# Hand-over from the SSD mixer to the first MLP in another order, and one output block split in place of plain fp32

### What is the reference?

```python
def mamba2_mixer(h, conv_buf, ssm_state, w_in, conv_w, conv_b, dt_bias, a_log, d_skip, norm_g, w_out):
    proj = h @ w_in
    ...
    y, h_final = ssd_scan(xs, dt, A, Bm, Cm, h0)
    y = y + xs * d_skip[:, None]
    y = y.reshape(b, l, D_INNER) * jax.nn.silu(z)
    yg = y.astype(jnp.float32).reshape(b, l, SSD_GROUPS, D_INNER // SSD_GROUPS)
    yg = yg * lax.rsqrt(jnp.mean(yg * yg, axis=-1, keepdims=True) + RMS_EPS)
    y = (yg.reshape(b, l, D_INNER) * norm_g).astype(h.dtype)
    return y @ w_out, new_conv, new_ssm

def squared_relu_mlp(h, w_up, w_down):
    a = jax.nn.relu(h @ w_up)
    return (a * a) @ w_down

x = x + mixer(rmsnorm(x, g_mix))
x = x + squared_relu_mlp(rmsnorm(x, g_mlp), w_up, w_down)
```

### What was edited?

- Block 29 is split like the others. It takes a place in the raw ring (block 31 takes its own raw buffer) and a split buffer, which moves the buffers of the blocks behind it by one: block 33 now waits for the products of block 31, and 34 for those of 29.
- GpSimd makes the low parts of 29 and 32, beside that of 33 which it made already. DVE makes those of 31 and 34 in two halves, and TensorE waits for each half by itself.
- ACT loads the square-root table before the last group's squares, and makes the high part of 33 before that group's `y_high` and of 34 right behind it. The squares of the first MLP's norm write to another tile and no longer wait for the state's sum; the first relu does.
- DVE in group 0 makes one block's low part after the time steps (`dt_end`) in place of before them.
- The bias rows lie in partitions 0, 32, 64 and 96, 97; their matmuls read 65 and 128 partitions in place of 33 and 2, and their clears cover all partitions. GpSimd places them after the norm's squares and all of its first three low parts. (These hunks are left out below.)

```diff
@@ -39,8 +39,8 @@
 LANES = (32, 64)
-B_ROWS = (0, 1, 32)
-BIASES = slice(64, 97)
+B_ROWS = (0, 32, 64)
+VG_ROW = 96
 PROMPT_CORES = (0, 2, 4, 6)
 SAMPLE_CORES = (1, 3, 5, 7)
@@ -53,7 +53,7 @@
-EXTRA = ((29,), (36, 45, 54), (39, 48) + tuple(range(57, 120, 8)), (40, 49, 58))
+EXTRA = ((31,), (36, 45, 54), (39, 48) + tuple(range(57, 120, 8)), (40, 49, 58))
 W_IN = BUFS * GROUPS
 W_OUT = 8
@@ -104,7 +104,6 @@
 O_RELEASES = [what for what in PROJ_RELEASES if what[0] == "o"]
-WHOLE = PROJ_ORDER.index(("o", 3, 0))
 SPARE = PROJ_ORDER.index(("o", 2, 1))
@@ -122,15 +121,14 @@
     released = [PROJ_ORDER.index(what) for what in PROJ_RELEASES]
-    released.remove(WHOLE)
-    n = b - (b > WHOLE) - (BUFS if b < SPARE else BUFS + 1)
-    before = released[n] if n < len(released) else n + 1
+    n = b - (BUFS if b < SPARE else BUFS + 1)
+    before = released[n] if n < len(released) else n
     return split_buffer(before)[0], before
-    return b + 1 - (b > WHOLE)
+    return b + 1
@@ -154,7 +152,9 @@
-POOL_LOWS = (B_MLP0 + 1, B_CM + 1, B_MLP1 + 1)
+POOL_LOWS = (o_block(3, 0), B_MLP0, B_MLP0 + 1, B_CM + 1, B_MLP1 + 1)
+HALVED = (o_block(2, 1), B_MLP0 + 2)
...
@@ -547,6 +554,8 @@
             pool.dma_start(conv_out, conv_rows[:, :, :]).then_inc(conv_stored, 16)
+            make_low(o_block(3, 0))
+            make_low(B_MLP0)
             make_low(B_MLP0 + 1)
             pool.wait_ge(st_add, GROUPS)
...
@@ -596,6 +606,13 @@
                 low_made(pe, b)
+            def tile_ready(b, k):
+                if b in HALVED and k == 0:
+                    pe.wait_ge(half_low, HALVED.index(b) + 1)
+                elif k == (2 if b in HALVED else 0):
+                    low_made(pe, b)
@@ -803,20 +820,12 @@
                 b = o_block(p, half)
-                if b == WHOLE:
-                    landed(pe, b)
-                    q = raw(b).rearrange("p (k n) -> p k n", k=4)
-                    for k in range(k0, k1):
-                        g = 2 * p + k // 2
-                        pe.wait_ge(yn_done, 2 * g + 2)
-                        mm = pe.matmul(ps[:, bank, :], normed(g)[:, k % 2, :], q[:, k, :], start=start and k == k0,
-                                       stop=stop and k == k1 - 1)
-                    if k1 == 4:
-                        mm.then_inc(o_done, 1)
-                    return mm
-                block_ready(b)
+                if k0:
+                    block_ready(b)
                 w = weights(b, 4)
                 for k in range(k0, k1):
+                    if k0 == 0:
+                        tile_ready(b, k)
                     pe.wait_ge(ylo_done, 2 * p + k // 2 + 1)
                     mm = three(ps[:, bank, :], [t[:, 4 * p + k, :] for t in (yT_hi, yT_lo)], [q[:, k, :] for q in w],
@@ -1008,8 +1018,6 @@
                 for b in range(split[0], min(end + 1, BLOCKS)):
-                    if b == WHOLE:
-                        continue
                     landed(act_e, b)
                     before = split_buffer(b)[1]
@@ -1167,10 +1175,12 @@
             prepare(B_MLP0)
+            nc.scalar.activation(root[:, 15:16], eps[:, 0:1], ACT.Sqrt).then_inc(warmed, 1)
             y_squares(GROUPS - 1)
-            nc.scalar.activation(root[:, 15:16], eps[:, 0:1], ACT.Sqrt).then_inc(warmed, 1)
             y_root(GROUPS - 1)
+            prepare(B_MLP0 + 1)
             y_high(GROUPS - 1)
+            prepare(B_MLP0 + 2)
             def norm(n, third):
@@ -1187,9 +1197,8 @@
                 act_e.wait_ge(x_added, 2 * n + 2)
-                if n == 0:
-                    act_e.wait_ge(st_add, GROUPS)
-                nc.scalar.activation(junk[:, 0, :], x[:, :], ACT.Square, accum_out=ss[:, 4 + n:5 + n]).then_inc(ss_done, 1)
+                nc.scalar.activation(yT_lo[:, 0:KT, :].rearrange("p k t -> p (k t)") if n == 0 else junk[:, 0, :], x[:, :],
+                                     ACT.Square, accum_out=ss[:, 4 + n:5 + n]).then_inc(ss_done, 1)
                 act_e.wait_ge(ss_done, NC + n + 1)
                 nc.scalar.activation(root[:, 4 + n:5 + n], ss[:, 4 + n:5 + n], ACT.Sqrt, bias=eps[:, 0:1], scale=1.0 / D)\
@@ -1201,7 +1210,7 @@
                 prepare(base + 1)
-                norm(n, base + 2)
+                norm(n, base + (3 if n == 0 else 2))
                 for c in range(FC):
                     if c:
@@ -1215,6 +1224,8 @@
                         act_e.wait_ge(rstd_done, NC + n + 1)
+                    if c == 0 and n == 0:
+                        act_e.wait_ge(st_add, GROUPS)
                     nc.scalar.activation(a_relu[:, c % 2, :], ps[:, UP + c % 2, :], ACT.Relu, scale=rstd[:, 4 + n:5 + n])\
                       .then_inc(relu_done, 1)
@@ -1289,13 +1300,21 @@
                 for b in range(split[0], min(end + 1, BLOCKS)):
-                    if b in POOL_LOWS or b == WHOLE:
+                    if b in POOL_LOWS:
                         continue
                     dve.wait_ge(hi_done, highs(b))
                 split[0] = max(split[0], end + 1)
+            def prepare_half(b, half):
+                dve.wait_ge(hi_done, highs(b))
+                cols = slice(half * HB // 2, (half + 1) * HB // 2)
+                nc.vector.tensor_tensor(low(b)[:, cols], raw(b)[:, cols], high(b)[:, cols].bitcast(F32),
+                                        ALU.subtract).then_inc(lo_done if half else half_low, 1)
+                split[0] = b + half
             dve.wait_ge(selected, 1)
@@ -1506,7 +1525,7 @@
                 prepare_next()
-                if g < GROUPS - 1:
+                if g and g < GROUPS - 1:
                     prepare_next()
                 if g == 0:
@@ -1516,6 +1535,7 @@
                                             ALU.mult, ALU.add).then_inc(dt_end, 1)
+                    prepare_next()
@@ -1524,8 +1544,9 @@
             add_earlier(GROUPS - 1)
-            prepare(o_block(2, 1))
+            prepare_half(o_block(2, 1), 0)
             gate_y(GROUPS - 1)
+            prepare_half(o_block(2, 1), 1)
             norm_y(GROUPS - 1)
             y_low(GROUPS - 1)
@@ -1551,6 +1572,8 @@
                     nc.vector.tensor_tensor(part, part, ps[:, ACC + half, :], ALU.add).then_inc(x_added, 1)
+                    if n == 0:
+                        prepare_half(B_MLP0 + 2, half)
                     if n < 3:
                         low_features(n, half)
...
```

More of the change, by code:

```diff
@@ L204, in program @@
         ones = sb("ones", [P, P])
+        vg_pick = sb("vg_pick", [P, P])
         eps = sb("eps", [P, 1])
@@ L310, in program @@
         b_cols, b_hi, b_lo = (conv_rows.rearrange("p a b -> p (a b)")[:, 48 * i:48 * i + 48] for i in range(3))
-        b_parts = [part.rearrange("p k t -> p (k t)")[BIASES, :] for part in (yT_hi, yT_lo)]
-        vg_parts = yT_hi.rearrange("p k t -> p (k t)")[0:2, :]
+        b_parts = [part.rearrange("p k t -> p (k t)") for part in (yT_hi, yT_lo)]
+        vg_parts = yT_hi.rearrange("p k t -> p (k t)")
         y_tile = u_act.rearrange("p a b -> p (a b)").unsqueeze(1)
@@ L335, in program @@
         hi_done, lo_done, pool_lo_done, w_used = sem("hi_done"), sem("lo_done"), sem("pool_lo_done"), sem("w_used")
+        half_low = sem("half_low")
         first_landed, first_done = sem("first_landed"), sem("first_done")
@@ L375, in program @@
             sem("vr_done"), sem("v_done"))
-        biased, vg_mm = sem("biased"), sem("vg_mm")
+        biased, vg_mm, pick_made = sem("biased"), sem("vg_mm"), sem("pick_made")
         diag_done, row_mm, rows_done = sem("diag_done"), sem("row_mm"), sem("rows_done")
@@ L514, in _ @@
             nc.gpsimd.memset(ones[:, :], 1.0).then_inc(made, 1)
+            nc.gpsimd.memset(vg_pick[:, :], 0.0).then_inc(pick_made, 1)
             pool.wait_ge(made, 3)
@@ L521, in _ @@
             pool.dma_start(bmix[:, :], bmix_in).then_inc(mix_landed, 16)
+            pool.wait_ge(pick_made, 1)
+            pool.wait_ge(cleared, 1)
+            nc.gpsimd.memset(vg_pick[VG_ROW:VG_ROW + 2, :], 1.0).then_inc(pick_made, 1)
+            pool.wait_ge(pick_made, 2)
             pool.wait_ge(dtw_landed, 16)
@@ L569, in bias_rows @@
                 for i, src in enumerate((b_hi, b_lo)):
-                    pool.dma_start(vg_parts.bitcast(F32)[i:i + 1, :], src[:, 32:48]).then_inc(b_placed, 16)
-            pool.wait_ge(pool_lo_done, 1)
+                    pool.dma_start(vg_parts.bitcast(F32)[VG_ROW + i:VG_ROW + i + 1, :], src[:, 32:48]).then_inc(b_placed, 16)
+            pool.wait_ge(pool_lo_done, 3)
+            pool.wait_ge(ss_done, NC + 1)
             bias_rows()
@@ L928, in bias_columns @@
                 pe.wait_ge(rows_done, 2)
-                pe.matmul(ps[:, gelu_bank(kind, i), :], root_parts[BIASES, :], b_parts[half][:, 512 * i:512 * i + 512],
+                pe.matmul(ps[:, gelu_bank(kind, i), :], root_parts[0:B_ROWS[2] + 1, :], b_parts[half][0:B_ROWS[2] + 1, 512 * i:512 * i + 512],
                           start=False, stop=True).then_inc(biased, 1)
@@ L936, in vg_rows @@
             def vg_rows():
```

(5 more changed lines are left out.)

### What did one profiled run look like?

How to read it: one execution, slowest core, us unless ns; L and a number is a source line. 1 busy time by engine, 2 the same in 40 slices (tenths; PEclk the granted TensorE clock), 3 DMA queues, 4 the chain that set the end, 5 groups by cost and what they waited for, 6 DMA issues and landing times.

```text
span 543.9 us, 7215 instructions; the slowest of 8 cores (541.8 to 543.9 us)
## 1 busy us (share of the span) xinstructions
PE 521.1 (96%) x2700; PEld 430.7 (79%) x2700; DVE 448.1 (82%) x556; ACT 396.4 (73%) x454; POOL 58.5 (11%) x66
## 2 busy tenths in 40 slices
PE   3899899999999999999889999999999999999995
PEld 2688788888888888888667888887778787888884
DVE  2767899898989998889678888878898869988874
ACT  5658468585857586768579888779986679878882
POOL 1201201010101020201343000021000030000000
PEclk9999999999999999999999999999999999999998
DMA  7996334343455373718898999999999999999941
GB/s 202 325 340 213 139 117 155 116 156 117 154 178 172 122 225 146 245 40 295 233 314 260 340 342 345 338 345 326 337 342 342 354 341 344 327 343 342 346 167 39
DMA packets 21507, 134.97 MB, mean 248 GB/s; under 512 B 3072, under 2 KB 3904, under 8 KB 6240
## 3 DMA queue, kind: packets, MB, share of 16 engines
q1 hardware_dynamic: 19584, 129.53, 70.7%
q0 software_dynamic: 1888, 4.98, 2.8%
HBM read 131.65 MB, written 2.79 MB: 247 GB/s over the span
## 4 chain that ended last, share of the span: by engine, by line
PE 78%; DVE 7%; ACT 6%; DMA 4%; issue 2%; SPq 2%; POOL 0%; ACTq 0%; DVEq 0%
PE ps L591 65%; DMA w_raw<-w_blocks 3%; DVE w_lo L1296 3%; ACT w_hi L1021 2%; PE ps L725 2%; PE ps L716 2%; PE ps L688 1%; PE ps L888 1%; DVE arena L1376 1%; DMA conv_rows<-vg 1%; ACT h L1021 1%; PE ps L744 1%; SPq L475 1%; PE ps L747 1%; PE ps L952 1%
## 5 line engine op out<-in xcount | busy, mean ns | idle before, releaser
L1296 DVE TENSOR_TENSOR w_lo<-w_raw,w_hi 128x2048 fp32r<-128x2048 f32 (+1 forms) x81 | 183.0, 2280 | 32.7 <-ACT w_hi L1021 32.3
L591 PE MATMUL ps<-w_hi,h 128*128 128x512 f32 (+1 forms) x656 | 198.5, 376 | 1.7 <-DVE h L1571 0.9
L1021 ACT ACTIVATE w_hi<-w_raw 128x2048 fp32r<-128x2048 f32 (+1 forms) x82 | 154.2, 1895 | 8.9 <-PE ps L591 4.7
L591 PEld LDWEIGHTS ps<-w_hi,h 128*128 128x128 f32 x656 | 119.6, 188 | 25.7 <-issue 2.2
L591 PE MATMUL ps<-w_lo,h 128*128 128x512 f32 (+1 forms) x328 | 121.2, 370 | 0.0
L591 PE MATMUL ps<-h,w_hi 128*128 128x512 f32 x368 | 115.0, 394 | 0.0
L591 PEld LDWEIGHTS ps<-h,w_hi 128*128 128x128 f32 x368 | 68.0, 188 | 13.5
L591 PE MATMUL ps<-h,w_lo 128*128 128x512 f32 x184 | 71.7, 390 | 0.0
L591 PEld LDWEIGHTS ps<-w_lo,h 128*128 128x128 f32 x328 | 61.9, 189 | 9.4
L591 PE MATMUL ps<-h 128*128 128x512 f32 x264 | 65.0, 393 | 1.5 <-DVE h L1296 1.4
L591 PEld LDWEIGHTS ps<-h 128*128 128x128 f32 x264 | 49.1, 188 | 13.3 <-DVE h L1296 2.2
(11 more groups left out here) (217 smaller groups left out, 670.6 us busy)
## 6 DMA issues: line engine op xcount, KB each, us to landing
w_raw<-w_blocks SPq DMA_DIRECT2D x102, 1024.0 KB, 11.8
arena<-w_blocks SPq DMA_DIRECT2D x17, 1024.0 KB, 10.6
arena<-hstate POOLq DMA_DIRECT2D x8, 256.0 KB, 3.1
st_out<-arena POOLq DMA_DIRECT2D x8, 256.0 KB, 3.0
arena<-x_in SPq DMA_DIRECT2D x3, 512.0 KB, 6.5
w_raw<-w_blocks SPq DMA_DIRECT2D x2, 512.0 KB, 11.7
x<-x_in SPq DMA_DIRECT2D x1, 512.0 KB, 8.9
arena<-wmix POOLq DMA_DIRECT2D x1, 512.0 KB, 10.4
```

The source lines that it names most:

```text
L591: mm = pe.matmul(out, left[a], right[b], start=first and n == 0, stop=last and n == 2)
L1021: nc.scalar.activation(high(b)[:, cols], raw(b)[:, cols], ACT.Copy).then_inc(hi_done, 1)
L1296: nc.vector.tensor_tensor(low(b)[:, cols], raw(b)[:, cols], high(b)[:, cols].bitcast(F32), ALU.subtract).then_inc(lo_done, 1)
```

### How fast was the old version?

| | us |
|---|---|
| device time, median of 3 (lowest to highest) | 545.54 (544.84 to 546.19) |
| the profiled execution's own time | 545.65 |
| its span on the slowest core | 543.9 |
| TensorE / DVE / ACT / GpSimd busy in the span | 521.1 / 448.1 / 396.4 / 58.5 |
| TensorE busy in 242 to 252, 252 to 262, 262 to 272, 272 to 290 us | 10.00, 9.65, 8.68, 15.40 |
| TensorE busy in 290 to 372 us | 82.00 |
| twelve split matmuls of 512 columns in the chain | 2.75 |

### What was predicted before the run?

It took group 0 and the hand-over to the first MLP, where TensorE waits for ACT and DVE, to decide the time. Block 37 3.9 us late and 1.5 us gained sum to +2.4; it predicted 547.7 us, between 543.0 and 550.5.

### Faster or slower?

Slower: a run takes 1.6% more time than it did.

| | before | after |
|---|---|---|
| device time, median (lowest to highest), us | 545.58 (544.84 to 546.19) | 554.16 (552.88 to 556.13) |
| ratio to before, 95% interval | | 1.0162 (1.0140 to 1.0184) |
| the profiled execution's own time, us | 545.65 | 556.13 |
| spans of the eight cores, us | 541.8 to 543.9 | 549.5 to 554.4 |
| mean granted clock of TensorE, by core | 0.996 to 0.999 | 0.979 to 0.990 |

The change made the kernel 1.6% slower, some 8.6 us, where 2 us were forecast; 554.16 lies above the range.

What follows compares the result with a forecast made beforehand.

Steps and rivals of the forecast that it cites:

- its own sum, +2.4 us: Block 37 3.9 us late, all hand-over gains counted, together with the 1.5 us gained in group 0.
- DVE's scan inputs for the last group start 1.7 us late: Hand-over: DVE lowers block 30 first, so scan inputs start some 1.7 us after 252.30, and the last group's y too.
- TensorE stand 2.8 us ahead of block 29's second half: Hand-over: ACT converts block 33 before the last y_high and y_low; TensorE stands about 2.8 us where it stood none.
- the hand-over: Stretch from the first mixer's output products to the first MLP, about 248 to 290 us, where TensorE waits for ACT and DVE.
- the 1.5 us of the forecast: Group 0: TensorE's only wait goes as DVE's subtraction of weights moves behind the time steps: -1.5 us.
- the hand-over's new order: Late conversions, y and bias loads at the hand-over: block 37 comes 3.9 us late, all gains there counted.
- the transposes of x: Hand-over: block 34's conversion comes before the features, so first transposes start at 272.0 instead of 269.20 us.
- the first MLP products: End of the hand-over: they come 4 us late, after block 34's conversion and the late transposes.
- block 33's conversion: Hand-over, on ACT: waits for the (2,1) product, takes 1.9 us, and stands ahead of the last y_high.
- the bias loads ahead of block 37: End of the hand-over: started by the last group's states, about 4 us late; their 6.81 us stand in the chain.
- The strongest way to the other side: Hand-over: block 33's wait hides, halved subtractions and earlier squares remove 4 us of gaps: near 542.5 us; faster by over 0.3%: 0.22.

### Why was the prediction wrong?

Forecast was 547.7 us (543.0 to 550.5), slower by 2 us (its own sum, +2.4 us, would give 547.9); measured was 554.16, slower by 8.6. The direction was right and the size was off by a factor of four.

**The main cause: GpSimd's subtractions stop DVE.** The change gave GpSimd two more subtractions of 128 x 2048 (for block 29, the output block that had been multiplied in plain fp32, and for 32, beside 33, the first two of the MLP), 4.6 us each, and placed all three where DVE has instructions that read two SBUF operands. Such an instruction did not run beside them: it stood still, and ended 0.13 to 0.15 us less than its own normal time behind GpSimd's end. Block 30's subtraction took 5.03 us in place of 2.29, a half of block 31's 2.80 (3.67 on another core) in place of 1.22, and the last group's `y_low` (the low part of its normed output, on which the last output products hang) 4.51 in place of 0.42. TensorE then waited 3.9 us ahead of the last group's states and 7.0 ahead of the second half of block 29's product. With GpSimd's three subtractions cut to 16 columns (the other low parts left out), and nothing else changed, the three took 2.29, 1.22 and 0.42, the waits were 1.1 and 2.9, and the kernel took 545.6 us, 1.0016 of the time before in place of 1.0162: 8.0 us. With only block 33's subtraction held until `y_low` was done, all work kept, it took 550.2 (1.0100): 3.4 us less. The Trainium skill, SBUF — State Buffer, "Who interferes with whom", says that a DVE instruction with two SBUF inputs contends with a GpSimd instruction that reads SBUF, but not with one that only writes it; the trace agrees, with 4.51 us for 0.42 beside a subtraction and 2.29 us for 2.29 beside a memset of GpSimd.

**The step that failed: subtractions on GpSimd were taken as free for DVE.** The prediction's sum has no term for GpSimd's work at all. It had DVE's scan inputs for the last group start 1.7 us late and TensorE stand 2.8 us ahead of block 29's second half. Those are the values that the chip shows once GpSimd is out of the way: 1.7 us late, counted on core 5 from the root-mean-square products of the group before, and a wait of 2.9. With GpSimd's subtractions in, the scan inputs came 4.4 us late and the wait was 7.0. In the kernel before, GpSimd made block 33's low part at the hand-over while DVE was adding PSUM to x and taking features from PSUM, and these kept their usual times (0.68 and 0.61 us):

```profile
267.78 5.21 POOL L501 TENSOR_TENSOR w_lo<-w_raw,w_hi 128x2048 fp32r<-128x2048 f32 x1 [18.42 <-ACT w_hi L1021]
...
268.46 0.68 DVE L1553 TENSOR_TENSOR x<-x,ps 128x512 f32<-128x512 f32 x1
```

This shows that GpSimd is free beside these instructions, not that it is free. The same trace had a small case of the hold, near its start: half a block's subtraction on DVE that started at 16.45 us, 0.15 behind a subtraction of GpSimd of 0.73 us, took 1.65 in place of 1.22 and ended 1.07 behind GpSimd's end.

**TensorE's clock was left out too.** Behind its two long waits TensorE ran at the lower of its two levels, 1.2 in place of 2.4 GHz: the granted clock was 0.80 from 252 to 262 us and 0.72 from 272 to 290 on the slowest core, 1.00 in the kernel before, and split matmuls started 0.43 us apart in place of 0.23. The products of the last states took 2.90 us in place of 1.46, and nine matmuls behind the second wait lost about 0.2 us each: some 3 us. With the subtractions cut the first of the two drops is gone (those products took 1.53): 2.7 and 4.1 us less of waiting and 1.4 of clock come to 8.2, near the 8.0; the smaller waits that came and went are about equal. The prediction priced every wait at full clock. When the clock falls is not settled by the length of the wait: behind the same wait of 2.9 us ahead of block 29's second half, seven of eight cores went slow within the nine products with the subtractions cut, and four of eight with block 33's subtraction held.

**What held.** TensorE's wait in group 0 (1.4 us on core 5, 1.5 on the slowest) went with DVE's moved subtraction: that move alone gave 543.5 us against 545.0, ratio 0.9985 (0.9971 to 0.9998), which is 0.1 to 1.6 us, so the 1.5 us of the forecast is possible and not confirmed. And the hand-over's new order cost about what was forecast (3.9 us): with GpSimd's subtractions cut, the kernel is 0.9 us slower than before although it holds two gains of 0.8 and 1.8 us by the ratios, so order and clock cost about 3.5 us; by TensorE's marks, the stretch from the root-mean-square products of group 6 to the second mixer's first bias product is 3.7 us longer (128.5 and 132.2).

**But that agreement is partly luck, and why the order lost is only half settled.** On the way, with GpSimd's subtractions cut, the transposes of x came 4.7 us late where 2.8 were forecast and the first MLP products 6.0 where 4 were (counted from the same mark, medians of the eight cores), some 1.8 us of it slow clock on core 5; 2.3 us came back before the second mixer's first bias product. The forecast put the loss on block 33's conversion (ACT's copy to its high part) ahead of the last `y_high` (the same for the last group's output), and then on the bias loads ahead of block 37. In the changed kernel nobody waited for the bias loads. With GpSimd's part cut and `y_high` moved ahead again, the first MLP products came 3.7 us earlier and the time did not fall (1.0022 of before): ACT waited 2.9 us for the bias loads, whose landing moved by only 1.2 us, block 37 came late, TensorE waited 2.0 us and ran its next 12 matmuls at a granted clock of about 0.8. So in that order the bias loads set the pace, as the chain of waits in the forecast had it at its end, and not the conversion; with the cut alone ACT waited 0.2 to 1.3 us for them, so the two lie close together there. What block 29's split itself costs was not tried alone.

**A gain that was missed.** The bias rows stand in no term of the forecast. Alone they gave 542.9 us against 545.0, ratio 0.9967 (0.9954 to 0.9980): TensorE needs 0.74 us from one full product to the next around a product of 33 rows, and 0.47 around one of 65. The Trainium skill, TensorEngine Tiling (Array Packing), "Key Properties", says that a change of tiling mode drains TensorE. That a product of 33 or of 2 rows is such a change, and one of 65 or 128 is not, would fit the 0.27 us; the runs show only the time.

**The strongest way to the other side** (542.5 us, the wait for block 33 hidden and the gaps gone) did not come: with GpSimd's subtractions in, the wait that should hide was the longest of all, and without them it was still 2.9 us.

### What carries over to other kernels?

Before work goes to an idle GpSimd, list the DVE instructions that it will run beside: here those that read two SBUF operands stood still until GpSimd's subtraction was done, and one of 0.4 us took 4.5. Place such work beside DVE instructions that read PSUM, which kept their times here; shorter pieces of it might also do, which was not tried. In a trace the hold shows as a longer instruction and not as idle time, so it stands in no list of waits of DVE. A TensorE wait is not priced by its length alone: look at the granted clock behind it, which here added some 3 us to 11 us of waiting. And small products between full ones deserve a look at their start-to-start times: here the rows that nine such places read were worth 0.3% of the kernel.

### What did the runs show of the hardware that was not expected?

GpSimd's hold on DVE was all or nothing: the held instruction ended 0.27 us (`y_low`, 0.42 by itself), 1.09 (a half block, 1.22) and 2.15 (a block, 2.29) behind GpSimd's end, so a little less than its own time each. It works the other way too: in the kernel before, a GpSimd subtraction that started 0.8 us ahead of the end of a DVE subtraction (267.35, and 265.83 + 2.28 = 268.11 us, core 5) took 5.21 us in place of 4.6, and one of GpSimd's masks at 54.56, started 1.1 us ahead of the end of another, took 2.00 in place of 1.04. GpSimd's memsets, which read nothing, held nothing: a DVE subtraction beside one took 2.29 us. And a load of 48 columns over the GpSimd queue landed about 5.1 us behind the state sum that released it in one run and 7.6 behind it in another (279.43 to 284.50 and 275.71 to 283.26 us), so that 2.5 of the 3.7 us won ahead of it were lost in it; why it took longer is not shown.
